# Branch B of a two-branch attention layer: row sums from a ones column on TensorE, maximum subtracted on GpSimd, one ScalarE exponential for two heads

**Trace summary.** The page is one execution under the profiler, slowest core; times in us unless marked ns, Lnnn a source line. Parts: engine busy times, 40 slices in busy tenths (PEclk is TensorE's granted clock), DMA queues, the critical chain, the costliest instruction groups (busy, mean ns, idle before and its releaser), DMA issues.

```text
span 549.3 us, 12686 instructions; the slowest of 8 cores (543.4 to 549.3 us)
## 1 busy us (share of the span) xinstructions
PE 437.3 (80%) x4044; PEld 221.1 (40%) x4102; DVE 299.5 (55%) x655; ACT 410.3 (75%) x736; POOL 165.1 (30%) x118
## 2 busy tenths in 40 slices
PE   0146489798888888888898888898888978799994
PEld 0042155454344444444444444444443434444441
DVE  0354548876026655556555556555556564356876
ACT  1300656335489999999999999999999999963442
POOL 1520798457101232322332322332321234220000
PEclk9999879999989999999999999999998998999998
DMA  7899769541901122122322122122127394979993
GB/s 108 208 155 220 150 212 208 158 148 43 163 1 32 30 43 46 30 50 41 49 43 46 30 50 41 30 43 47 30 33 134 59 117 70 122 149 323 330 342 153
DMA packets 77875, 58.83 MB, mean 107 GB/s; under 512 B 55138, under 2 KB 69234, under 8 KB 77044
## 3 DMA queue, kind: packets, MB, share of 16 engines
q1 hardware_dynamic: 67060, 36.42, 27.0%
q0 software_dynamic: 10752, 21.60, 22.4%
HBM read 48.12 MB, written 10.50 MB: 107 GB/s over the span
## 4 chain that ended last, share of the span: by engine, by line
PE 34%; ACT 21%; issue 18%; DMA 15%; DVE 6%; POOL 5%; SPq 1%; ACTq 1%; DVEq 0%; POOLq 0%
ACT big L864 13%; PE psum L760 10%; DMA big<-x 6%; PE psum L647 6%; ACT big L878 6%; PE psum L662 5%; PE psum L706 5%; DMA big<-w_ada 4%; DMA big<-big 4%; PE psum L629 2%; PE psum L734 2%; PE psum L593 1%; DVE big L1091 1%; POOL big L491 1%; POOL big L480 1%
## 5 line engine op out<-in xcount | busy, mean ns | idle before, releaser
L864 ACT ACTIVATE big<-psum 128x1024 bf16<-128x1024 f32 x256 | 272.5, 1219 | 5.8 <-PE psum L648 5.7
L491 POOL TENSOR_TENSOR big<-big 128x1536 bf16<-128x1536 f32 (+1 forms) x32 | 84.5, 2640 | 219.9 <-DVE big L1105 219.9
L1091 DVE CUSTOM_DVE_ANT_0 big<-psum,big 128x384 f32<-128x384 f32 (+1 forms) x128 | 76.7, 600 | 109.6 <-PE psum L734 109.3
L647 PE MATMUL psum<-big 64*128 64x512 bf16 x256 | 96.0, 381 | 40.9 <-ACT big L864 33.6
L878 ACT ACTIVATE big<-big 128x384 f32<-128x384 f32 (+1 forms) x128 | 103.3, 807 | 0.4 <-DVE big L1091 0.4
L648 PE MATMUL psum<-big 64*128 64x512 bf16 x256 | 98.1, 390 | 0.0
L662 PE MATMUL psum<-big 128*128 128x65 bf16 x2048 | 86.0, 195 | 0.3 <-ACT big L864 0.2
L662 PEld LDWEIGHTS psum<-big 128*128 128x128 bf16 x2048 | 70.5, 98 | 36.2 <-issue 36.1
L706 PE MATMUL psum<-big 128*128 128x512 bf16 x308 | 82.2, 384 | 2.8 <-issue 0.4
L647 PEld LDWEIGHTS psum<-big 64*128 64x128 bf16 x256 | 23.0, 93 | 123.7 <-issue 123.6
L760 PE MATMUL psum<-big 128*128 128x512 bf16 x250 | 55.3, 379 | 0.9 <-issue 0.6
(11 more groups left out here) (112 smaller groups left out, 523.6 us busy)
## 6 DMA issues: line engine op xcount, KB each, us to landing
big<-x SPq DMA_DIRECT2D x24, 512.0 KB, 8.6
out<-big SPq DMA_DIRECT2D x15, 512.0 KB, 5.8
big<-w_ada POOLq DMA_DIRECT2D x6, 1024.0 KB, 11.2
big<-x POOLq DMA_DIRECT2D x8, 512.0 KB, 9.5
big<-w_col POOLq DMA_DIRECT2D x13, 256.0 KB, 8.8
big<-big SPq DMA_DIRECT2D x80, 32.0 KB, 3.9
scr<-row POOLq DMA_DIRECT2D x1, 2048.0 KB, 23.3
big<-w_out POOLq DMA_DIRECT2D x8, 256.0 KB, 5.1
```

The source lines that it names most:

```text
L491: e.tensor_tensor(out=P4[hb][:, :, jsl], in0=s4[hb][:, :, jsl], in1=den[:, i0:i0 + 4].unsqueeze(2).broadcast_to([128, 4, 128 * (c1 - c0)]) ...
L647: e.matmul(bank(sL), QKA[lo, 4, ksl], QKA[lo, hp, qsl], start=True, stop=True)
L864: e.activation(out=PT[i % 4], in_=psum[:, sL:sL + 2, :], func=AF.Exp, scale=0.125).then_inc(s_exp, 1)
L1091: e.tensor_tensor_reduce(out=s4[hb][:, h % 4, jsl], in0=bank(7)[:, 0:128 * (c1 - c0)], in1=BT[:, h, jsl], scale=-0.125, scalar=nsink[:, h: ...
```

**Timings so far.**

- median of 3 runs: 552.42 us (551.96 to 560.62)
- profiled execution: 550.81 us, span of the slowest core 549.3 us
- busy in the span: PE 437.3, ACT 410.3, DVE 299.5, POOL 165.1 us
- busy between 200 and 300 us, in the loop: ACT 100.00, PE 88.23, DVE 56.00, POOL 28.01 us

**Task.**

```python
h = rms_norm(x, g_pre) * (1 + scale) + shift            # adaLN
qa, ka, va, ga, qb, kb, vb, gb = split(h @ w_in)        # 8 query heads, 2 key/value heads in each branch
oa = global_attention(rope(rms_norm(qa)), rope(rms_norm(ka)), va) * silu(ga)
ob = window_attention(qb, kb, vb, rel_table, sink) * silu(gb)
y = concatenate([oa, ob]) @ w_out
x = x + gate * rms_norm(y, g_post)

def window_attention(...):      # blocks of 128 queries against 3 x 128 keys
    s = q @ k.T * scale + bias  # masked to +-128 tokens
    m = maximum(max(s), sink)
    e = exp(s - m)
    p = e / (sum(e) + exp(sink - m))
    return p @ v
```

**Patch.** GpSimd now computes maximum-subtracted scores (`pool_b_shift`, one head at a time, in place, f32). ScalarE takes the exponential of two heads at once, without accumulation, straight into the bf16 tile P4, every second iteration. The transposed tile holds unnormalised exponentials. TensorE multiplies them as the stationary operand with V and its column of ones, so the result has queries on partitions and the row sums in column 64; this is done by half blocks. VectorE adds the sink's term, takes the reciprocal and normalises 256 output columns (`dve_b_norm`), and TensorE transposes the f32 result (`pe_b_tr`) before the gate product. The jobs of the last two iterations of a block are placed anew, some of them ahead of A's product with V (`early`).

```diff
@@ schedule
-                work[m0 + 6].append(("atr", G - 1, 0, 0))
-                work[m0 + 7].append(("bpv", G - 1, 0, 0))
+                early[m0 + 6].append(("atr", G - 1, 0, 0))
+                work[m0 + 6].append(("bpv", G - 1, 0, 0))
+                early[m0 + 7].append(("bpv", G - 1, 1, 0))
+                work[m0 + 7].append(("btr", G - 1, 0, 0))
@@ sp_program
-                    e.wait_ge(s_bn, 2 * n + hb + 1)
+                    e.wait_ge(s_bex, 4 * n + 2 * hb + 2)
@@ pool_program (pool_b_norm is removed)
+            for m in range(nM):
+                pool_b_shift(e, m // 8, m % 8)
+                if m % 4 == 3:
+                    pool_late_loads(e, m // 8, m // 4 % 2)
+        def pool_b_shift(e, n, h):
+            c0, c1 = keys(n)
+            t = s4[h // 4][:, h % 4, 128 * c0:128 * c1]
+            e.wait_ge(s_ttr, 8 * n + h + 1)
+            e.tensor_scalar(out=t, in0=t, scalar1=-1.0, scalar2=nm[:, 8 * n + h:8 * n + h + 1], op0=ALU.mult, op1=ALU.add).then_inc(s_bsh, 1)
@@ pe_program, loop
                 pe_b_qk(e, m // 8, m % 8)
+                pe_work(e, early[m])
                 pe_a_pv(e, 2 * m)
                 pe_a_pv(e, 2 * m + 1)
-                for k, a, b, part in work[m]:
...
+                pe_work(e, work[m])
@@ pe_b_pv
-            for c in range(c0, c1):
-                for u, parts in ((0, lo), (1, hi)):
-                    mm = e.matmul(bank(6, parts), V66[:, 4 * (n - 1 + c) + 2 + u, 0:64], pt[:, :, u, :, c, :], start=(c == c0), stop=(c == c1 - 1))
+            for h in range(4):
+                for c in range(c0, c1):
+                    mm = e.matmul(bank(6)[:, 66 * h:66 * h + 65], PTB[n % 2][:, 12 * hb + 3 * h + c, :], V66[:, 4 * (n - 1 + c) + 2 + h // 2, 0:65],
+                                  start=(h == 0 and c == c0), stop=(h == 3 and c == c1 - 1))
             mm.then_inc(s_bpv, 1)
+        def pe_b_tr(e, n):
+            pe_wait_bank6(e, ("btr", n, 0))
+            e.wait_ge(s_bon, 2 * n + 2)
+            for j in range(4):
+                mm = e.transpose(bank(6)[:, 128 * j:128 * j + 128], OnB[:, 128 * j:128 * j + 128], ident_f)
+            mm.then_inc(s_btr, 1)
@@ act_program, loop
-                if 1 <= m <= nM:
-                    act_b_exp(e, (m - 1) // 8, (m - 1) % 8)
+                if m >= 2 and m % 2 == 0:
+                    act_b_exp(e, (m - 2) // 2)
@@ act_b_exp (p is the pair of heads)
-            e.wait_ge(s_ttr, 8 * n + h + 1)
-            e.activation(out=t, in_=t, func=AF.Exp, scale=-1.0, bias=nm[:, 8 * n + h:8 * n + h + 1], accum_out=den[:, 8 * n + h:8 * n + h + 1]).then_inc(s_bex, 1)
+            e.wait_ge(s_bsh, 2 * p + 2)
+            e.activation(out=P4[hb][:, hsl, jsl], in_=s4[hb][:, hsl, jsl], func=AF.Exp).then_inc(s_bex, 1)
@@ dve_program (dve_b_den is removed; dve_b_out follows the transpose)
+        def dve_b_norm(e, n, hb):
+            k = 2 * n + hb
+            ops = bank(6)[:, 0:264].rearrange("p (u j d) -> p u j d", u=2, j=2)
+            o4 = OnB[:, 256 * hb:256 * hb + 256].rearrange("p (j u d) -> p u j d", j=2, u=2)
+            e.wait_ge(s_bpv, k + 1)
+            e.wait_ge(s_bes, k + 1)
+            e.tensor_tensor(out=den.rearrange("p (u j) -> p u j", u=2), in0=ops[:, :, :, 64],
+                            in1=es[:, 4 * k:4 * k + 4].rearrange("p (u j) -> p u j", u=2), op=ALU.add).then_inc(s_bden, 1)
+            e.wait_ge(s_bden, k + 1)
+            e.reciprocal(out=den, in_=den).then_inc(s_br, 1)
+            e.wait_ge(s_br, k + 1)
+            e.tensor_tensor(out=o4, in0=ops[:, :, :, 0:64], in1=den.rearrange("p (u j) -> p u j", u=2).unsqueeze(3).broadcast_to([128, 2, 2, 64]),
+                            op=ALU.mult).then_inc(s_bon, 1)
```

More of the change, by code:

```diff
@@ L118, in build_program @@
         o_B = region(7680)
-        o_SM = region(1024)
+        o_SM = region(1032)
         assert off[0] <= TOTAL_WORDS
@@ L174, in build_program @@
         nm = f32v(small(128), 128)
-        den = f32v(small(128), 128)
+        den = f32v(small(4), 4)
+        ident_f = f32v(small(128), 128)
         es = f32v(small(128), 128)
@@ L178, in build_program @@
         rc = f32v(small(8), 8)
-        assert sm[0] <= o_SM + 1024
+        assert sm[0] <= o_SM + 1032
         wab = [bf16v(o_G + i * 2048, 2048).rearrange("p (k n) -> p k n", k=8) for i in range(4)]
@@ L202, in build_program @@
         On = f32v(o_A + 2048, 512)
-        ident_f = f32v(o_A + 2560, 128)
+        OnB = f32v(o_A + 2560, 512)
         etmp = [f32v(o_A + 3072 + i * 512, 512) for i in range(2)]
@@ L254, in build_program @@
         s_bqk, s_ttr, s_bts, s_bex, s_bes = sem("s_bqk"), sem("s_ttr"), sem("s_bts"), sem("s_bex"), sem("s_bes")
-        s_bden, s_br, s_bn, s_bpv, s_bo = sem("s_bden"), sem("s_br"), sem("s_bn"), sem("s_bpv"), sem("s_bo")
+        s_bden, s_br, s_bon, s_bpv, s_btr, s_bo = sem("s_bden"), sem("s_br"), sem("s_bon"), sem("s_bpv"), sem("s_btr"), sem("s_bo")
+        s_bsh = sem("s_bsh")
         s_bp0 = sem("s_bp0")
@@ L288, in build_program @@
         work = [[] for _ in range(nM)]
+        early = [[] for _ in range(nM)]
         feats = []
@@ L319, in build_program @@
         gate_number = {job: k for k, job in enumerate(gates)}
-        in_bank6 = [w[0:3] for ws in work for w in ws if w[3] == 0] + [("atr", 15, 0), ("bpv", NT - 1, 0)]
+        in_bank6 = [w[0:3] for m in range(nM) for w in early[m] + work[m] if w[3] == 0]
+        in_bank6 += [("atr", 15, 0), ("bpv", NT - 1, 0), ("bpv", NT - 1, 1), ("btr", NT - 1, 0)]
         order6 = {job: k for k, job in enumerate(in_bank6)}
@@ L353, in sp_program @@
                     if n >= 2:
-                        e.wait_ge(s_bpv, n - 1)
+                        e.wait_ge(s_bpv, 2 * (n - 1))
                     e.dma_start_transpose(out=PTB[n % 2][:, 12 * hb:12 * hb + 12, :], in_=P4[hb].rearrange("p h j -> p (h j)")).then_inc(d_ptb[hb], 16)
@@ L439, in pool_program @@
                     e.dma_start(out=wslot[SLOT_GA[i]], in_=wcol_v[5 + i]).then_inc(d_slot[SLOT_GA[i]], 16)
[L440 to L457, removed]
+            e.wait_ge(s_rss, 12)
@@ new lines, in pool_program @@
+            e.wait_ge(s_rst, 12)
+            for hb in range(2):
+                e.memset(P4[hb][:, :, 0:128], 0.0).then_inc(s_bp0, 1)
+            for m in range(nM):
[7 more added lines that the diff above has]
+            e.tensor_scalar(out=t, in0=t, scalar1=-1.0, scalar2=nm[:, 8 * n + h:8 * n + h + 1], op0=ALU.mult, op1=ALU.add).then_inc(s_bsh, 1)
@@ new lines, in pool_late_loads @@
+        def pool_late_loads(e, n, hb):
+            if n >= 13 and n < 15:
+                for ch in (4 * (n - 13) + 2 * hb, 4 * (n - 13) + 2 * hb + 1):
+                    if ch == 4:
+                        e.wait_ge(s_g2, 2)
+                    e.dma_start(out=woslot[SLOT_WO[ch]], in_=wout_v[:, ch, :]).then_inc(d_wo[ch], 16)
+            if n == 4 and hb == 1:
+                e.wait_ge(s_f, number[("ga", 0, 3)] + 1)
+                e.dma_start(out=wslot[SLOT_GA[3]], in_=wcol_v[8]).then_inc(d_slot[SLOT_GA[3]], 16)
+            if n == 11 and hb == 1:
+                e.wait_ge(s_f, number[("qb", 3, 3)] + 1)
+                e.dma_start(out=wgate, in_=wada_v[4]).then_inc(d_wgate, 16)
+            if n == 12 and hb == 1:
+                e.wait_ge(s_f, number[("gb", 3, 3)] + 1)
+                e.wait_ge(s_g1, 1)
+                e.dma_start(out=wgate, in_=wada_v[5]).then_inc(d_wgate, 16)
@@ L480, in pool_rope @@
                 e.tensor_tensor(out=a[:, 1, :], in0=a[:, 1, :], in1=b[:, 1, :], op=ALU.add).then_inc(s_radd, 1)
[L482 to L492, removed]
         def pe_program(e):
@@ L558, in pe_program, with pe_work @@
                     pe_a_tr(e, 15)
-                if tb == 3:
-                    pe_b_pv(e, NT - 1)
+                if tb in (3, 4):
+                    pe_b_pv(e, NT - 1, tb - 3)
+                if tb == 5:
+                    pe_b_tr(e, NT - 1)
+        def pe_work(e, jobs):
+            for k, a, b, part in jobs:
+                if k == "bpv":
+                    pe_b_pv(e, a, b)
+                elif k == "btr":
+                    pe_b_tr(e, a)
+                elif k == "atr":
+                    pe_a_tr(e, a)
+                elif k == "g1":
+                    pe_gate(e, a)
+                elif k == "g2":
+                    pe_gate_bcast(e, a)
+                else:
+                    pe_feat(e, k, a, b, part)
         def pe_transpose(e, nt, fills):
@@ L668, in pe_a_tr @@
             if g == 0:
-                e.wait_ge(s_init, 7)
+                e.wait_ge(s_init, 6)
             e.wait_ge(s_apc, 2 * g + 2)
@@ L681, in pe_wait_bank6 @@
             if kind == "bpv":
+                e.wait_ge(s_bon, 2 * a + b + 1)
+            elif kind == "btr":
                 e.wait_ge(s_bo, a + 1)
@@ L734, in pe_b_qk, with pe_b_pv @@
             e.matmul(bank(7)[:, 0:128 * (c1 - c0)], QB[parts, j, qsl], KB[parts, ksl], start=True, stop=True).then_inc(s_bqk, 1)
-        def pe_b_pv(e, n):
```

(83 more changed lines are left out.)

**Predicted.** The prediction took the loop over VectorE, GpSimd and ScalarE, not ScalarE alone, to set the pace: 48 times 5.0 and 16 times 5.7 make 331 us against 328 before, so 553 us, range 535 to 572 us.

**After the run.** Run time went up by 7.9%.

The kernel became slower: 596.65 us against 552.87 us before, medians of runs on the same chip. The ratio is 1.0785, 95% interval [1.0748, 1.0822]. In some executions the cores of one die run at a lower granted clock and take some per cent longer; the ratios leave these out, and where one of them was profiled a core of the other die is read. The profiled execution's slowest core has a span of 595.0 us against 549.3 us.

The account below looks back on a forecast made before the run.

Parts of the forecast that it names:

- ScalarE's saving: ScalarE's exponentials of B in the loop: one for two heads saves 0.58 us a pair, 37 us over 64 pairs.
- The loop over GpSimd: Scores of B from VectorE over GpSimd to ScalarE's paired exponential: closes in about 5.0 us for two heads, against 5.13.
- The last two iterations of a block: VectorE's normalising chain delays the scores and TensorE waits for bank 6: 5.7 us for the two, 16 times.
- The strongest way to a slower end: GpSimd takes 0.8 us a head beside VectorE, adding 0.3 us per pair: about 572 us; slower by over 2%, 0.32.

**Why the prediction was wrong.**

The prediction was 553 us, no clear change, with 535 to 572 us as its range; the kernel took 596.65 us. The main cause is the chain of jobs through PSUM bank 6 that the change puts into the last two iterations of each block of eight: A's transpose, B's product for four heads, VectorE's normalisation, the product for the other four, normalisation again, B's transpose. With the old single product in its place, B's sums and normalisation left out, and GpSimd and the paired exponential kept, the kernel took 551.48 us.

- **ScalarE's saving: right, somewhat too large.** A pair of heads was to cost ScalarE about 0.7 us instead of 1.28, 37 us over 64 pairs. In the trace the next instruction starts 0.72 us after a pair's on average, and before it started 0.59 us after a head's (the forecast had read a single one, of 0.64), so about 30 us are saved.
- **The loop over GpSimd: right, a little too short.** Maximum on VectorE, subtraction on GpSimd and exponential on ScalarE were to close in about 5.0 us for two heads, which takes back most of that saving. GpSimd took 0.59 us for most heads (0.5 forecast; mean 0.63). Without the one long stall, 6.1 us, iterations 0 to 5 take about as long as before, 5.2 us for two on average: 254.5 - 6.1 = 248.4 us in all, or 246.3 with the load behind that stall moved, against 248.5 before, where 48 times 5.0 would be 240. With the old product, moving the paired exponential one iteration later brought 551.48 down to 540.71 us: GpSimd's time was on the path, as forecast.
- **The last two iterations of a block: the failed step.** The prediction saw that VectorE's normalisation would delay the scores there and that TensorE would wait for bank 6, and put it at 5.7 us for the two. They took 7.57, where before they took 5.36. The difference to the forecast, 1.87 us in about 16 blocks, is 30 us. What was mis-sized is how little covers each handoff of the bank; TensorE's own work in these iterations grew by only 0.4 us. The bank goes back to TensorE only after VectorE's reading, and between two jobs TensorE has just A's product (0.65 us) or the scores to do. It waited 0.42, 0.63, 0.70 and 0.92 us in one block, and then A's scores were late for ScalarE too. The chain's weight in the whole is shown twice more: with ScalarE taking each head by itself and GpSimd out, the kernel stayed at 591.19 us and these two iterations at 7.44, and with the normalisation cut to one copy it fell to 571.29 us.
- **The clock: not in the sum.** In seven of the fourteen full blocks TensorE's granted clock fell in iteration 7 or 0, to half its speed for some 3 us. There these two iterations take 7.94 us on average; in six blocks without a drop, leaving out the one with the gate product, 6.59 us. As an estimate, 7 times 1.35, about 9 us of the slowdown come this way. With the shortened normalisation the clock stayed at 1.00 in these iterations of all fourteen blocks. The Trainium skill (TensorE: Matmul & The Clock Gate, "A second HAM failure mode: psum-queue depth-cycling") says that short idles of TensorE between groups of matmuls, in a kernel that cycles through PSUM banks (here the jobs share one), can make its clock go back and forth; the trace agrees in one block looked at closely, with 0.50 granted after waits of 0.63 to 0.92 us. That it fell in some blocks and not in others, no run explains: where it held TensorE also worked only 2.31 us of the 4.15 of iteration 7.
- **One wait not seen.** The loads that GpSimd issues were put in order behind subtractions. One of them waits for TensorE's first gate product in block 13, and the next two heads stood behind it: one iteration of 8.85 us. The prediction had no term for it. With that load alone moved, the kernel took 588.94 us, 7.7 us less.
- **Behind the loop.** That part grew from 66.6 to 72.4 us. It begins with the last iteration's jobs in the same chain, and the clock in its first 7.4 us is 0.77, where it was 1.00. With the old product this part is back at 66.6 us. It is counted to the chain.

The sum, by the profiled executions: 34.0 us in the last two iterations, 6.0 us in the other six (the stall of block 13), 5.8 us behind the loop, 45.8 us; the spans differ by 45.7. The strongest way to a slower end that the prediction named, 0.8 us for a head on GpSimd, was not what happened: 21 of the 128 heads took more than 0.8 us there, each beside a VectorE operation with two inputs from SBUF (0.89 us at 313.38 us, for one). The Trainium skill (GPSIMD Engine Reference, "1. Specifications") says that the two engines contend for their shared way to SBUF when VectorE reads two inputs from there; the trace agrees, with 0.89 us beside such an operation and 0.59 for most heads.

**What to carry to other kernels.**

In this kernel a job that left its result in a shared PSUM bank cost its own time and the whole way over the reading engine until the bank was free, unless other work of the same queue lay between. When a change splits one such job into three, as here B's product into two products and a transpose, count each handoff (about 1.4 us here from a product's end to the next use of the bank) against what stands between them, and not the busy times. And when an engine of the loop takes over a step, look at everything else in its queue: a wait that was harmless behind slack work stalls the loop once its work is on the path.

**What the runs showed of the hardware that was not expected.**

- TensorE's clock fell to 0.50 though in the block shown it never waited longer than 0.92 us at a time: it worked 1.22 and 1.01 us in the two stretches of 2 us before. With two handoffs shorter by some 0.55 us it held 1.00 from 200 to 400 us, where the changed kernel had 0.93 in the first half and 0.97 in the second.
- The length of a record is not what an instruction costs. ScalarE's exponential of 128x4, used for the sink's term, has records of 480 ns behind an instruction that reads out the accumulated sum (19 of them, 9.1 us from 200 to 400 us before the change) and of 189 ns in the changed kernel (17, 3.2 us), behind a plain exponential. But the next instruction starts 0.10 us after it in both kernels.
